# Plain products for all 128 units of U in a decoder block with expert retrieval

**Profile.** One profiled execution on the slowest core, in us unless ns is written; L12 is line 12 of the kernel. 1 busy time (PEld: TensorE's weight loads), 2 busy tenths in 40 slices (PEclk: granted clock), 3 DMA queues, 4 the chain that ended last, 5 costly groups with the idle time before them and its releaser, 6 DMA issues.

```text
span 1807.0 us, 24722 instructions
## 1 busy us (share of the span) xinstructions
PE 1762.8 (98%) x8980; PEld 1493.7 (83%) x8980; DVE 1296.3 (72%) x2239; ACT 707.9 (39%) x1089; POOL 942.7 (52%) x742
## 2 busy tenths in 40 slices
PE   8999999999999999999999999899999999999998
PEld 6777788888888878888999999888888888888886
DVE  7455422458799978875877778635888888888964
ACT  6433322443333223233332333345444444444464
POOL 6323244434347777776666666605566665664200
PEclk9999999999999999999999999999999999999999
DMA  6212132348765534443433444567999999999821
GB/s 209 96 59 68 43 112 93 117 149 329 251 210 156 165 123 149 143 124 120 137 129 131 139 136 146 171 234 253 370 371 368 378 373 378 367 373 375 320 82 47
DMA packets 155577, 361.16 MB, mean 200 GB/s; under 512 B 32064, under 2 KB 73024, under 8 KB 155328
## 3 DMA queue, kind: packets, MB, share of 16 engines
q1 hardware_dynamic: 100976, 257.47, 41.5%
q0 software_dynamic: 34816, 67.41, 10.4%
q10 hardware_dynamic: 19664, 34.70, 5.3%
HBM read 298.44 MB, written 61.01 MB: 199 GB/s over the span
## 4 chain that ended last, share of the span: by engine, by line
PE 95%; issue 2%; DVE 2%; ACT 1%; another core or an unknown queue 1%; DMA 0%; ACTq 0%; DVEq 0%
PE pair L843 21%; PE pair L615 18%; PE pair L617 17%; PE pair L616 17%; PE pair L863 5%; PE pair L865 5%; PE pair L864 5%; PE pair L725 1%; PE pair L745 1%; PE pair L807 1%; PE pair L666 1%; PE pair L715 0%; PE pair L851 0%; DVE wl L1639 0%
## 5 line engine op out<-in xcount | busy, mean ns | idle before, releaser
L569 POOL DMA_INDIRECT gates<-gate_val,gate_at x384 | 444.8, 1158 | 211.8 <-issue 110.6
L552 POOL TENSOR_TENSOR wl<-raw,wh 128x1024 fp32r<-128x1024 f32 x85 | 205.5, 2425 | 310.0 <-ACT wh L1049 310.0
L1049 ACT ACTIVATE wh<-raw 128x1024 fp32r<-128x1024 f32 x283 | 297.7, 1056 | 151.8 <-PE pair L617 122.1
L615 PE MATMUL pair<-wh,act_h 128*128 128x512 f32 x768 | 298.9, 389 | 0.0
L617 PE MATMUL pair<-wh,act_l 128*128 128x512 f32 x768 | 298.8, 389 | 0.0
L616 PE MATMUL pair<-wl,act_h 128*128 128x512 f32 x768 | 298.8, 389 | 0.0
L1639 DVE TENSOR_TENSOR wl<-raw,wh 128x1024 fp32r<-128x1024 f32 x198 | 240.5, 1218 | 66.2 <-ACT wh L1049 50.7
L588 POOL DMA_INDIRECT picked<-score_dram,score_at x128 | 149.5, 1168 | 166.3 <-PE pair L617 110.3
L843 PE MATMUL pair<-hh,wh 128*128 128x512 f32 x576 | 225.1, 391 | 3.5 <-issue 3.2
L843 PE MATMUL pair<-hl,wh 128*128 128x512 f32 x576 | 224.8, 390 | 0.0
L843 PE MATMUL pair<-hh,wl 128*128 128x512 f32 x576 | 224.8, 390 | 0.0
(11 more groups left out here) (279 smaller groups left out, 3381.0 us busy)
## 6 DMA issues: line engine op xcount, KB each, us to landing
raw<-stream SPq DMA_DIRECT2D x338, 512.0 KB
score_dram<-gout ACTq DMA_DIRECT2D x128, 256.0 KB
gates<-zeros SPq DMA_DIRECT2D x48, 512.0 KB, 6.0
score_in<-score_dram SPq DMA_DIRECT2D x128, 192.0 KB
gate<-gates SPq DMA_DIRECT2D x128, 192.0 KB
gates<-gate_val,gate_at POOLq DMA_INDIRECT x384
x<-xT SPq DMA_DIRECT2D x4, 512.0 KB, 6.8
picked<-score_dram,score_at POOLq DMA_INDIRECT x128
```

Source lines behind the costliest of these rows:

```text
L552: nc.gpsimd.tensor_tensor(wl[:, n % SL, :], raw[:, n % RAW, :], wh[:, n % SL, :].bitcast(F32), ALU.subtract).then_inc(lo_done, 1)
L569: nc.gpsimd.indirect_dma_start(gate_list, bass.IndirectOffsetOnAxis(ap=gate_at[:, r, k:k + 1], axis=0), gate_val[:, r, k:k + 1], None).the ...
L615: nc.tensor.matmul(out, ah, bh, start=start, stop=False)
L1049: nc.scalar.activation(wh[:, n % SL, :], raw[:, n % RAW, :], ACT.Copy).then_inc(hi_done, 1)
```

**Old kernel.**

| | before |
|---|---|
| time, median of 3 runs (lowest to highest) | 1763.96 us (1763.51 to 1764.14) |
| span of the profiled execution | 1807.0 us |
| mean granted TensorE clock of the profiled execution | 0.989 |
| TensorE matmul busy | 1762.8 us (98%), 8980 matmuls |
| VectorE busy | 1296.3 us (72%) |
| ScalarE busy | 707.9 us (39%) |
| GpSimd busy | 942.7 us (52%) |

**Reference program.**

```python
def peer(h, w_q, k1, k2, u, v):            # h: 512 tokens x 1024
    ...                                    # ids, gates: 8 heads x 16 of 16384 experts for each token
    u_sel = u[ic]
    act = jax.nn.gelu(jnp.einsum('td,thkd->thk', hc, u_sel), approximate=False)
    wgt = gc.astype(hc.dtype) * act
    return jnp.einsum('thk,thkd->td', wgt, v[ic])
```

**Change tried.** Units 64 to 119 of U are made as the others are. The seven-product scheme goes with all that serves it: token quarters, sums of weights, joins, their buffers and semaphores. ScalarE and VectorE take the high and low part of each unit and ScalarE its eviction, as for units 0 to 63. The wait that kept the first read-back of scores until unit 119 was used is replaced by one for the routing's end; a wait of TensorE for the last join, ahead of the first turning of x, by one for the copies of routing scores.

```diff
 def lows_before(n, by_dve):
-    return sum(low_by_dve(k) == by_dve and not paired(k) for k in range(n))
+    return sum(low_by_dve(k) == by_dve for k in range(n))
...
                 elif b == 0:
-                    sp.wait_ge(unit_used, U_DENSE + PAIR_END)
+                    sp.wait_ge(pick_ready, 2)
...
 (TensorE)
-            for u in range(PAIR_U):
-                for c in range(DC):
-                    for which in range(3):
-                        score_chunk(u, c, which)
-            pe.wait_ge(sc_out, N_PQ)
-            pe.wait_ge(th_done, 4)
-            pe.wait_ge(tl_done, 4)
-            for p in range(PAIR_N):
-                pair_products(p)
-            for u in range(PAIR_END, NK):
+            for u in range(NK):
                 for c in range(DC):
                     for which in range(3):
                         score_chunk(u, c, which)
                 if u == NK - TAIL_U + 1:
-                    pe.wait_ge(part_added, 4 * PAIR_N)
+                    pe.wait_ge(sc_out, N_PQ)
                     turn_x(0, 2).then_inc(x_turned, 1)
...
 (ScalarE)
-                if u < PAIR_U - SL or u >= PAIR_END:
-                    next_high(U_DENSE + u)
-                act.wait_ge(early_done, kept_before(u + 1))
-                keep(u)
+                next_high(U_DENSE + u)
+                act.wait_ge(early_done, u + 1)
                 act.dma_start(score_dram[u], gout[:, u % 4, :]).then_inc(score_kept[u % 4], 16)
...
-                if not paired(U_DENSE + u):
-                    scores_out(u)
-                elif u % 2 == 0:
-                    pair_steps(pair_of(U_DENSE + u))
-                if T_AT <= u < T_AT + 4:
-                    token_quarter(u - T_AT)
...
+                scores_out(u)
...
 (VectorE, behind the routing)
-            pair_sums_1(0)
-            pair_sums_2(0)
-            for k in range(4):
-                pair_low(0, k)
-            pair_sums_1(1)
-            pair_sums_2(1)
-            for p in range(PAIR_N):
-                if p >= 1:
-                    add_parts(p - 1)
-                for k in range(4):
-                    low_of_next(p, k)
...
-            for u in range(PAIR_END, NK):
+            while low_due[0] < U_DENSE + NK - LEAD - 1 + SL:
+                low(low_due[0])
+                low_due[0] += 1
+            for u in range(NK - LEAD - 1, NK):
                 low(U_DENSE + u + SL)
```

More of the change, by code:

```diff
@@ L291, in peer_block_kernel @@
         rt.close()
[L293 to L298, removed]
         ex = ExitStack()
@@ L382, in peer_block_kernel @@
         early_done = sem("early_done")
[L383 to L391, removed]
         low_own = sem("low_own")
@@ L452, in wait_low @@
         def wait_low(eng, n):
-            if paired(n):
-                eng.wait_ge(pair_lo, 4 * pair_of(n) + 2)
-            elif low_by_dve(n):
+            if low_by_dve(n):
                 eng.wait_ge(low_own, lows_before(n + 1, True))
@@ L836, in score_chunk @@
                         pe.wait_ge(pq_out, N_PQ)
-                    elif u >= PAIR_END and u < PAIR_END + 2:
-                        pe.wait_ge(part_added, 4 * (PAIR_N - 2 + u - PAIR_END) + 1)
                     else:
-                        pe.wait_ge(early_done, kept_before(u - 1))
+                        pe.wait_ge(early_done, u - 1)
                     wait_low(pe, U_DENSE + u)
@@ L853, in turn_x @@
                 return last
[L855 to L895, removed]
@@ L1260, in scores_out @@
                 nc.scalar.activation(gout[:, u % 4, :], psum[u % 2][:], ACT.Copy).then_inc(early_done, 1)
-                if u < PAIR_U - SL or u >= PAIR_END:
-                    next_high(U_DENSE + u)
-                act.wait_ge(early_done, kept_before(u + 1))
-                keep(u)
-            def keep(u):
-                act.dma_start(score_dram[u], gout[:, u % 4, :]).then_inc(score_kept[u % 4], 16)
[L1270 to L1316, removed]
-                if p >= 1:
[L1318 to L1321, removed]
-                    high(U_DENSE + PAIR_END + 4)
-                    high(U_DENSE + PAIR_END + 5)
-                    keep_pair(p)
-                    high(U_DENSE + PAIR_END + 6)
-                    high(U_DENSE + PAIR_END + 7)
@@ L1328, in token_quarter @@
-            def token_quarter(k):
-                act.wait_ge(t_ready, k + 1)
-                which = (T1, T2, T4, T3)[k]
-                nc.scalar.activation(th[:, which].rearrange("p c t -> p (c t)"), sums[:, 0:2, :].rearrange("p s w -> p (s w)"),
-                                     ACT.Copy).then_inc(th_done, 1)
+                next_high(U_DENSE + u)
+                act.wait_ge(early_done, u + 1)
+                act.dma_start(score_dram[u], gout[:, u % 4, :]).then_inc(score_kept[u % 4], 16)
@@ L1345, in gelu @@
                 if b == LEAD:
-                    act.wait_ge(early_done, kept_before(NK))
+                    act.wait_ge(early_done, NK)
                 elif 2 <= b < LEAD or b > LEAD + 1:
@@ L1364, in _ @@
                         nc.scalar.activation(top[:], top[:], ACT.Exp).then_inc(gexp, 1)
-                if not paired(U_DENSE + u):
-                    scores_out(u)
-                elif u % 2 == 0:
-                    pair_steps(pair_of(U_DENSE + u))
-                if T_AT <= u < T_AT + 4:
-                    token_quarter(u - T_AT)
-                if u == PAIR_U - 5:
-                    pair_high(0, 0)
-                    pair_high(0, 1)
-                elif u == PAIR_U - 4:
-                    pair_high(0, 2)
-                    pair_high(0, 3)
+                scores_out(u)
                 if u == NK - TAIL_U + 2:
@@ L1636, in low @@
             def low(n):
-                dve.wait_ge(hi_done, highs_before(n + 1))
+                dve.wait_ge(hi_done, n + 1)
                 nc.vector.tensor_tensor(wl[:, n % SL, :], raw[:, n % RAW, :], wh[:, n % SL, :].bitcast(F32),
@@ L1770, in add_row @@
                                                in1=sparse_sum[:], op0=ALU.mult, op1=ALU.add).then_inc(row_added, 1)
-            def left_low():
-                if low_due[0] < U_DENSE + PAIR_U:
-                    low(low_due[0])
-                    low_due[0] += 1
-            def tokens(part, k, j):
-                return part[:, k * KHALF:(k + 1) * KHALF, j * THALF:(j + 1) * THALF].bitcast(F32)
-            quarter_a = sums[:, 0:2, :].rearrange("p s w -> p (s w)").rearrange("p (c t) -> p c t", c=KHALF)
@@ L1783, in _ @@
-            quarter_b = sums[:, 2:4, :].rearrange("p s w -> p (s w)").rearrange("p (c t) -> p c t", c=KHALF)
-            def difference(k, j, k2, j2, made_so_far):
-                if made_so_far:
-                    dve.wait_ge(tl_done, made_so_far)
-                mark(nc.vector.tensor_tensor(quarter_a, tokens(hh, k, j), tokens(hh, k2, j2), ALU.subtract))
-                link(nc.vector.tensor_tensor(quarter_b, tokens(hl, k, j), tokens(hl, k2, j2), ALU.subtract))
-                left_low()
-                nc.vector.tensor_tensor(quarter_a, quarter_a, quarter_b, ALU.add).then_inc(t_ready, 1)
@@ L1794, in minus_last @@
-            def minus_last(k, j, made_so_far):
-                dve.wait_ge(tl_done, made_so_far)
-                link(nc.vector.tensor_tensor(quarter_a, tokens(hh, k, j), quarter_a, ALU.subtract))
-                left_low()
-                nc.vector.tensor_tensor(quarter_a, quarter_a, tokens(hl, k, j), ALU.add).then_inc(t_ready, 1)
-            def token_low(k):
-                dve.wait_ge(th_done, k + 1)
-                dve.wait_ge(t_ready, k + 1)
-                which = (T1, T2, T4, T3)[k]
-                nc.vector.tensor_tensor(tl[:, which], quarter_a, th[:, which].bitcast(F32), ALU.subtract).then_inc(tl_done, 1)
@@ L1808, in _ @@
-            dve.wait_ge(zero_out, 16 * ZEROS)
-            difference(0, 1, 0, 0, 0)
-            token_low(0)
-            minus_last(1, 1, 1)
-            token_low(1)
-            minus_last(1, 0, 2)
-            token_low(2)
-            difference(1, 1, 0, 1, 3)
-            token_low(3)
-            while low_due[0] < U_DENSE + PAIR_U:
-                left_low()
-            wh_flat = wh[:].rearrange("p s w -> p (s w)")
-            wl_flat = wl[:].rearrange("p s w -> p (s w)")
-            def pair_parts(p):
-                n, half = U_DENSE + PAIR_U + 2 * p, KHALF * P
-                first, second = raw[:, n % RAW, :], raw[:, (n + 1) % RAW, :]
-                return n, first[:, 0:half], first[:, half:], second[:, 0:half], second[:, half:]
@@ L1829, in pair_sums_1 @@
-            def pair_sums_1(p):
-                n, a11, a12, a21, a22 = pair_parts(p)
-                if p >= 1:
-                    dve.wait_ge(pair_lo, 4 * p)
-                else:
-                    dve.wait_ge(tl_done, 4)
-                for k in (n, n + 1):
-                    dve.wait_ge(raw_in[k % RAW], 16 * (k // RAW + 1))
-                link(nc.vector.tensor_tensor(sums[:, 0, :], a21, a22, ALU.add))
```

(67 more changed lines are left out.)

**Estimate beforehand.** The prediction took TensorE's matmul stream to bound the kernel: 1764 us plus 22.4 us for the lost seven-product scheme, less 1 us for dropped joins and changes of unit kind, gives 1785 us, range 1758 to 1790.

**After the run.** Slower: a run takes 1.2% more time than it did.

| | before | after |
|---|---|---|
| time, median (lowest to highest) | 1763.84 us (1763.51 to 1764.14) | 1785.69 us (1784.87 to 1786.91) |
| ratio to before, 95% interval | | 1.0123 [1.0111, 1.0136] |
| span of the profiled execution | 1807.0 us | 1783.6 us (its own time: 1785.36 us) |
| mean granted TensorE clock | 0.989 | 0.998 |
| TensorE matmuls | 8980 | 7972 |

The kernel became 21.85 us slower. The two spans say the opposite, 23 us less, and the reason has to be found before any row of them is compared.

What follows compares the result with a forecast made beforehand.

Steps and rivals of the forecast that it cites:

- What bounds the stretch: Units 64 to 119 of U: only TensorE's matmuls count; VectorE's sums, low parts and joins are beside the path.
- The price of the stream: TensorE, 28 pairs: two plain units take 10.88 us, a pair 10.08 us; the change gives back 0.80 us a pair, 22.4 us.
- What comes back besides: End of the pairs: dropping the joins and the changes between the two kinds of unit returns about a microsecond.
- the pauses of the trace are not in the timed runs: Pair stretch: nearly 40 us of profiled pauses, about the 43 us of span over timed, mostly absent from timed runs.
- the reason given for them: Pair stretch: most pauses come from recording almost twice as many instructions per microsecond.
- the change would have won 17 us: Pair stretch, other side: pauses are in timed runs and go with short matmuls; about 1747 us; chance of faster 0.13.

**Why the prediction was right, and where one of its reasons was not.**

The change replaces, for 56 of 128 units, seven products of half-width matmuls a pair by plain full-width ones. The main cause of the measured 21.85 us is that TensorE, which never waits while it works through these units, needs 22.4 us more for the plain matmuls.

- **What bounds the stretch: right.** The forecast was that only TensorE's matmuls count, and that VectorE's work for the scheme runs beside them. With VectorE's sums and joins cut from full width to 8 columns (VectorE 102 us less busy in all) the kernel before took 1762.66 instead of 1764.07 us.
- **The price of the stream: right.** It was 0.80 us a pair: two plain units are 48 matmuls at 226.7 ns, 10.88 us; a pair is 84 of half the columns (256) at 120 ns, 10.08 us. With 12 pairs instead of 28 the time was 1775.59 us, 10.1 us under the kernel after where 12 x 0.80 gives 9.6. With the plain units cut into halves, the time rose from 1785.69 to 1803.96 us, where the same two prices give 17.9 us (5.76 instead of 5.44 us a unit). From the first matmul of U to the first turning of x, a second trace of the kernel before has 1124.68 - 488.07 = 636.6 us, and the trace after 658.3: 21.65 us apart, which is 22.4 less the 0.73 us that the next point is about. The rest of the program is the same to within 0.6 us on each side.
- **What comes back besides: right in size.** The forecast was that dropping the joins and the changes between the two kinds of unit returns about a microsecond. In the second trace of the kernel before, TensorE waited 0.73 us for the joins of the last pair, and the turning of x behind them took 3.84 us instead of 3.57; both are gone.
- **That the pauses of the trace are not in the timed runs: right, but the reason given for them fell.** The profile before has 39 us more in its pairs than 2,352 matmuls at 120 ns need, and by it the change would have won 17 us. The prediction set this excess aside since the span exceeded the timed median by 43 us, and that was the reading that decided the sign. It holds: 13 timed executions of the kernel before had spans of 1761.9 to 1763.1 us. But the prediction put the excess down to recording almost twice as many instructions per microsecond, and this step failed. The same program, recorded again, had a span of 1762.8 us beside its own time of 1764.57 and none of the excess; 2,544 half-width matmuls of halved plain units, recorded, filled their 305.00 us window without a pause; and the first trace has a pause of 3.16 us among its plain matmuls too. The excess belonged to that one execution, and the conclusion came out right because the comparison of span and time carries it whatever the cause. The prediction also took all of it for pauses: some 27.5 us are, and some 11.8 us are matmuls 0.213 us apart instead of 0.12, at a granted clock of 0.50 behind the pauses. What made the pauses is not settled. The number of instruction transfers (queue q8) does not tell the two executions of the kernel before apart: 71 packets in both.

The Trainium skill, in "TensorE: Matmul & The Clock Gate", section "Back-to-back issue gap", gives an isolated gap of N / 2.4 + 2.5 ns for N columns, and says that in a real kernel weight loads and matmuls set the spacing together. By its formula a pair's stream would be 84 x 109.2 ns = 9.17 us against 48 x 215.8 ns = 10.36 us (estimates from that page), and the change would cost 33 us; the traces have 120 and 226.7 ns, and they decide: 22.4 us. Both measured spacings lie about 10.9 ns over the formula's. Whether weight loads make that up, as the other sentence would have it, no run here shows, since each of these matmuls has one.

**What to carry to other kernels.**

Price a scheme that trades matmuls for fewer columns by the distance between starts of both widths, measured in the kernel: seven products for eight promised one eighth of 304.6 us, 38 us, and gave 22.4, because each of 2,352 half-width matmuls cost 6.7 ns (120 against 113.3) more than half of a full one. It was still worth having, as VectorE and ScalarE carried its extra work in time that TensorE did not wait for. Where the span of a profiled execution lies clearly over the timed median, find the stretch with the excess first and price it from undisturbed pieces of the trace; a second recording tells whether the excess belongs to the program.

**What the runs showed of the hardware.**

- In one execution of the kernel before, TensorE paused in bursts of gaps of about 1 us, put down to issue, 28 in the stretch of half-width matmuls, and once for 3.16 us among full-width ones; a second recorded execution of the same program had none of these. The first one's row reads 322.10 us for 2,356 matmuls at clock 0.95, the second's 282.20 us for 2,336 at 1.00.
- In that execution the granted clock fell to 0.50, the level of 1.2 GHz, behind such gaps. Matmuls of 256 columns then started 0.213 us apart, where it was 0.12 at 1.00: 1.8 times the distance at half the clock.
- The spacing of float32r matmuls with a weight load each was 226.7 ns at 512 columns and 120 ns at 256, at granted clock 1.00, the level of 2.4 GHz. Worked out from the two: (226.7 - 120) / 256 = 0.417 ns a column and some 13 ns that do not shrink with the columns. The 120 ns were the same with much and little work of VectorE beside them: VectorE was busy for 253.20 of 282.20 us in one case and for 64.99 of 305.00 us in the other.
